# Delta layer: the input projection of two blocks together by seven half products, weights streamed in chunks

**Trace summary.** One profiled execution on the slowest core, in us unless ns is written; L12 is line 12 of the kernel. 1 busy time (PEld: TensorE's weight loads), 2 busy tenths in 40 slices (PEclk: granted clock), 3 DMA queues, 4 the chain that ended last, 5 costly groups with the idle time before them and its releaser, 6 DMA issues. The chain is left out here.

```text
span 3984.7 us, 59814 instructions
## 1 busy us (share of the span) xinstructions
PE 3818.9 (96%) x23330; PEld 2661.0 (67%) x23330; DVE 2603.1 (65%) x4954; ACT 1358.6 (34%) x2905; POOL 921.7 (23%) x542
## 2 busy tenths in 40 slices
PE   8999999999999999998999999998999999999987
PEld 5565565555566666665888888887666665666644
DVE  5565666666677767774566666664356777778885
ACT  1222222222111111112333333333345555666563
POOL 0444344344123333231122222222000000000000
PEclk9999999999999999999999999998999999999999
DMA  7333343342544444335000000003201000000000
GB/s 261 140 133 144 127 146 136 117 148 106 189 155 155 133 146 147 128 108 183 25 25 28 23 28 23 20 18 104 75 25 38 32 19 25 33 19 19 19 3 30
DMA packets 199263, 342.12 MB, mean 86 GB/s; under 512 B 22277, under 2 KB 102474, under 8 KB 198858
## 3 DMA queue, kind: packets, MB, share of 16 engines
q1 hardware_dynamic: 198986, 338.26, 24.3%
HBM read 298.90 MB, written 39.33 MB: 85 GB/s over the span
## 5 line engine op out<-in xcount | busy, mean ns | idle before, releaser
L271 PE MATMUL e_ps<-arena 128*128 128x386 f32 (+1 forms) x1960 | 653.9, 487 | 4.4 <-DMA arena<-l_w_in 1.8
L271 PEld LDWEIGHTS e_ps<-arena 128*128 128x128 f32 x1960 | 364.4, 190 | 249.3 <-issue 18.9
L271 PE MATMUL o_ps<-arena 128*128 128x320 f32 x1624 | 461.4, 435 | 14.8 <-PEq L67 3.9
L1757 PE MATMUL d_ps<-hT_in,arena 128*128 128x128 f32 x3072 | 392.1, 282 | 6.6 <-ACT hT_in L1982 4.6
L271 PEld LDWEIGHTS o_ps<-arena 128*128 128x128 f32 x1624 | 300.9, 191 | 143.8 <-issue 14.7
L1757 PEld LDWEIGHTS d_ps<-hT_in,arena 128*128 128x128 f32 x3072 | 359.2, 193 | 22.2 <-ACT hT_in L1982 5.8
L2728 PE MATMUL s_ps<-s_w_out,arena 128*128 128x512 f32 x512 | 242.8, 612 | 0.0
L2523 PE MATMUL s_ps<-hT_in,arena 128*128 128x128 f32 x2016 | 234.2, 275 | 0.0
L2523 PEld LDWEIGHTS s_ps<-hT_in,arena 128*128 128x128 f32 x2016 | 230.4, 192 | 2.4 <-issue 1.4
L663 PE MATMUL e_ps<-e_w_out,e_gt 128*128 128x512 f32 x512 | 224.3, 596 | 0.0
L1204 PE MATMUL o_ps<-o_w_out,o_gt 128*128 128x512 f32 x512 | 222.3, 592 | 0.0
(11 more groups left out here) (545 smaller groups left out, 6887.2 us busy)
## 6 DMA issues: line engine op xcount, KB each, us to landing
arena<-l_w_in SPq DMA_DIRECT2D x48, 1024.0 KB, 7.8
arena<-l_w_in SPq DMA_DIRECT2D x32, 1040.0 KB, 8.3
xb<-x SPq DMA_DIRECT2D x64, 512.0 KB, 4.7
arena<-l_w_in SPq DMA_DIRECT2D x16, 1544.0 KB, 8.9
arena<-l_w_in SPq DMA_DIRECT2D x16, 1280.0 KB, 7.6
arena<-l_w_in SPq DMA_DIRECT2D x32, 504.0 KB, 6.8
arena<-l_w_in SPq DMA_DIRECT2D x16, 768.0 KB, 7.3
o_scratch<-w_ada SPq DMA_DIRECT2D x16, 768.0 KB
```

Source lines behind the costliest of these rows:

```text
L271: m = pe.matmul(bank[(g + k) % 2][:, 0:self.n], rows[:, kk * P:(kk + 1) * P], cols[:, kk, :], start=(kk == 0 and k in (0, 1, 4)), stop=(kk ...
L1757: m = pe.matmul(bank[c % 2][:, t * P:(t + 1) * P], W_in[:, k, (4 * c + t) * P:(4 * c + t + 1) * P], hT[:, k * P:(k + 1) * P], start=(k == ...
```

**Timings so far.**

| what | us |
|---|---|
| median of three executions | 3992.34 (3987.08 to 3994.43) |
| span of the profiled execution | 3984.7 |
| its PE busy | 3818.9 (96%) |
| its DVE busy | 2603.1 (65%) |
| its ACT busy | 1358.6 (34%) |
| its POOL busy | 921.7 (23%) |

**Reference program.**

```python
h = rmsnorm(x, g_pre) * (1 + scale) + shift
p = h @ w_in                      # of its 3792 columns the delta layer needs 2056
qkv, z, b, a = p[:, :1536], p[:, 1536:2048], p[:, 2048:2052], p[:, 2052:2056]
o = gated_deltanet(qkv, z, b, a, conv_w, a_log, dt_bias, g_norm)

# in gated_deltanet
qkv = jax.nn.silu(causal_conv(qkv, conv_w))          # 4 taps along the rows
...
def step(S, inp):                                    # chunks of 64 rows, in order
    v_new = u_c - einsum('bhck,bhkv->bhcv', w_c, S)
    o = einsum('bhck,bhkv->bhcv', qg_c, S) + einsum('bhij,bhjv->bhiv', attn_c, v_new)
    S = S * gl_c[..., None, None] + einsum('bhck,bhcv->bhkv', kg_c, v_new)
    return S, o
```

**Modification.** The delta layer projects two blocks (a pair m: blocks 2m and 2m+1) together. Rows, the inner dimension and columns are halved, and the four quarters of the result are made from seven products of quarters or their sums, in three groups: q, k, v in two groups of 2 x 384 columns, and z, b, a in one of 2 x 260. A group's product is 12 matmuls of 128x128 (3 units of 4), or 4 matmuls with 260 columns (2 units of 2). A pair has 56 units, 28 of which go into each of two bodies.

- ScalarE copies products 0 and 2 of a group to SBUF, and VectorE adds products 1, 3, 4, 5 and 6 (`combine`), taking turns on two PSUM banks. VectorE and GpSimd make two sums each of the rows.
- The weights' four sums are made by GpSimd in the first 12 blocks of the odd layer (`sum_quarters`), with loads of the four quarters and stores of the sums to DRAM.
- The delta layer keeps no weights. A ring of 6 slots holds one factor each (128 x 1536 values, or 1040), 21 per pair, loaded again for each pair: `load(n)` waits until product n-6 is made. Four slots are loaded during the last pair of the odd layer, before the parts of `mod`.
- The projection runs further ahead: pair 0 and half of pair 1 come ahead of the first body, the bodies of blocks 0 to 12 hold half a pair each. Those of 13, 14 and 15 hold none; the sparse layer's pieces are spread over these three, and its weights are loaded at the end of block 12's body, not at the start of block 14's.
- x is normalised five blocks ahead, not three; `hb` has two slots, `cv` and `zba` have four. The scratch of dynamic DMA is set to 1024.

```diff
+    KINDS = ((0, 0), 3, (1, 0), 0, 1, 2, (1, 1))
+    UNITS = (3, 2, 3)
...
+    def load(self, eng, n):
+
+        group, k = divmod(n, 7)
+        g, slots = group % 3, len(self.ring)
+        w, kind = self.width(g), self.KINDS[k]
+        if n >= slots:
+            eng.wait_ge(*self.made.upto(n - slots))
...
+        dst = self.ring[n % slots][:, 0:4 * w].rearrange("p (k n) -> p k n", k=4)
+        eng.dma_start(dst, src).then_inc(self.ring_in[n % slots].sem, 16)
...
+    def unit(self, pe, bank, n, u):
...
+            pe.wait_ge(self.ring_in[n % len(self.ring)].sem, 16 * (n // len(self.ring) + 1))
+            if k == 0:
+                pe.wait_ge(*(self.added.upto(group - 1, 4) if g else self.hT_ready.upto(m, 2)))
+            if k == 1:
+                pe.wait_ge(*(self.added.upto(group - 1, 5) if g else self.xsum.upto(m, 2)))
+            if k == 2:
+                pe.wait_ge(*self.copied.upto(group, 1))
+            if k == 3:
+                pe.wait_ge(*self.added.upto(group, 1))
+                pe.wait_ge(*self.xdiff.upto(m, 1))
...
+        to, w = bank[(group + k) % 2], self.width(g)
+        rows = (self.a11, self.s2, self.a12, self.s3, self.s1, self.a22, self.s4)[k]
+        cols = self.ring[n % len(self.ring)]
+        opens = k in (0, 1, 4)
+        if g == 1:
+            for kk in (2 * u, 2 * u + 1):
+                made = pe.matmul(to[:, 0:w], rows[:, kk * P:(kk + 1) * P], cols[:, kk * w:(kk + 1) * w],
+                                 start=opens and kk == 0, stop=(kk == 3), skip_group_check=True)
+        else:
+            for kk in range(4):
+                made = pe.matmul(to[:, u * P:(u + 1) * P], cols[:, kk * w + u * P:kk * w + (u + 1) * P],
+                                 rows[:, kk * P:(kk + 1) * P], start=opens and u == 0 and kk == 0, stop=(kk == 3),
+                                 skip_group_check=True)
...
+    def combine(self, dve, bank, group, n):
+
+
+        dve.wait_ge(*self.made.upto(7 * group + (1, 3, 4, 5, 6)[n]))
+        frm = self.frm(bank, group, (1, 3, 4, 5, 6)[n])
+        c12, c21, c22 = self.part(group, 0, 1), self.part(group, 1, 0), self.part(group, 1, 1)
+        if n == 0:
+            dve.wait_ge(*self.copied.upto(group, 1))
+            dve.tensor_tensor(c12, c21, frm, ALU.add).then_inc(*self.added.inc())
...
+            def sum_quarters(i):
+
+                w11, w12, w21, w22 = (quarters[:, n].rearrange("p k c -> p (k c)") for n in range(4))
+                pool.wait_ge(*quarters_in.upto(i))
+                pool.tensor_tensor(w12, w12, w11, ALU.subtract).then_inc(*quarter_part.inc())
...
+RING_AT, RING_SLOTS, RING_EARLY = 14400, 6, 4
...
-            for n in range(16):
-                if n % 4 == 0:
-                    pe.wait_ge(*own.weights(n // 4))
-                project(0, n)
+            for n, u in own.units(0):
+                own.unit(pe, bank, n, u)
...
+            for at, (n, u) in enumerate(own.units(1)[0:28]):
...
-                pieces = list(range(16))
+                m, opening = projected(i)
+                units, pieces = [], []
+                if m:
+                    units = own.units(m)[0:28] if opening else own.units(m)[28:]
+                elif b.last:
                     pieces = ["latent", (1, 0), (1, 1), (2, 0), (2, 1), (2, 2), (2, 3), None, None, "latent", (3, 0), (3, 1),
                               (3, 2), (3, 3)]
                 elif b.last2:
-                    pieces = [None, None, None, (1, 0), (1, 1), (2, 0), (2, 1), (2, 2), (2, 3), (3, 0), (3, 1), (3, 2), (3, 3)]
+                    pieces = [(2, 2), None, (2, 3), None, (3, 0), None, (3, 1)] + [None] * 5 + [(3, 2), (3, 3)]
+                else:
+                    pieces = [None] * 12 + [(1, 0), (1, 1), (2, 0), (2, 1)]
```

More of the change, by code:

```diff
@@ L1017, in odd_layer @@
         orders = {n: sem("order_" + n) for n in ("act", "dve", "pool")}
-        started = [s.start() for s in (S_ready, catT_ready, r_ready, y_made, qkT_made, rot_ready, stored, ada_made, ada_stored)]
+        started = [s.start() for s in (S_ready, catT_ready, r_ready, y_made, qkT_made, rot_ready, stored, ada_made, ada_stored,
+                                       quarters_stored)]
         block = ctx.enter_context(nc.Block())
@@ L1051, in body @@
                 i, r = b.i, b.r
+                summed = rows
                 if not b.last:
                     load_ada(i)
+                if summed:
+                    load_quarters(i)
                 if not b.last_pair:
@@ L1069, in body @@
                     sp.wait_ge(*own.made.upto(2 * BLOCKS - 1))
-                    ahead.load_weights(sp)
+                    sp.wait_ge(*quarters_stored.upto(SUM_BLOCKS - 1))
+                    for n in range(RING_EARLY):
+                        ahead.load(sp, n)
                     sp.wait_ge(ada_stored.sem, 16 * (BLOCKS - 2) + 1)
@@ L1531, in body @@
                         rotate(i + 1, (u + 1) % 4, 4 * b.r + (6 if b.p else 3))
+                    if not (isinstance(i, int) and i >= SUM_BLOCKS):
+                        sum_quarters(i)
                     pool.wait_ge(*lnn_ready.upto(i))
@@ L1556, in delta_layer @@
     seg_d, big_d, lev_d = consts
-    WA = DELTA_W
     with ExitStack() as ctx:
@@ L1565, in sig @@
             return Signal(sem(name), per)
-        W_in, beside = own.W_in, Carve(arena, KT * WA)
-        assert beside(3 * D).shape == mod.rows.shape and beside(D).shape == mod.pre.shape
+        beside = Carve(arena, 4 * D)
         scale_row = sb("scale_row", [P, D])
         shift_row = sb("shift_row", [P, D])
-        hb = sb("hb", [P, D])
-        xss = sb("xss", [P, 1])
-        xrs = sb("xrs", [P, 1])
+        hb = sb("hb", [P, 2, D])
+        second = sb("second", [P, D])
+        row_sums = beside(4, 512)
+        xss = sb("xss", [P, 2])
+        xrs = sb("xrs", [P, 2])
         eps = sb("eps", [P, 1])
-        cv = sb("cv", [P, 2, 12, P + 3])
+        cv_last = sb("cv", [P, 2, 12, P + 3])
+        cv = [beside(12, P + 3) for _ in range(2)] + [cv_last[:, n] for n in range(2)]
+        assert beside.at <= RING_AT
         convw = sb("convw", [P, 4, 12])
-        zba = sb("zba", [P, 2, 520])
+        zba = sb("zba", [P, 4, 520])
         z, ba = zba[:, :, 0:512], zba[:, :, 512:520]
@@ L1643, in delta_layer @@
         xss_ready, hs_ready, h_ready = sig("xss"), sig("hs"), sig("h_ready")
-        hT_made, hT_ready = sig("hT_made", 2), sig("hT_ready", 2)
-        proj_made, proj_ready = sig("proj_made", 5), sig("proj_ready", 5)
+        own.place(sem, hT, second, row_sums, cv, [zba[:, n] for n in range(4)])
         halo_ready, conv_ready, cexp_ready, cln_ready, csig_ready, act_ready = sig("halo"), sig("conv"), sig("cexp"), sig("cln"), sig("csig"), sig("silu")
@@ L1660, in delta_layer, with projected @@
         orders = {n: sem("order_" + n) for n in ("act", "dve", "pool")}
-        started = [s.start() for s in (proj_ready, oa_ready, hT_made, h_stored, oa_stored)]
+        started = [s.start() for s in (oa_ready, oa_stored)]
+        def projected(i):
+            if -1 <= i <= BLOCKS - 4:
+                return (i + 3) // 2, i % 2 == 1
+            return None, None
         def over_pipeline(eng, body):
@@ L1685, in _ @@
                 sp.sem_inc(s, 1)
+            for n in range(RING_EARLY, len(own.ring)):
+                own.load(sp, n)
             with nc.allow_non_contiguous_dma(reason="small tables"):
@@ L1688, in _, with next_rows @@
                     sp.dma_start(dst, src).then_inc(loaded.sem, 16)
[L1689 to L1695, removed]
-            def body(b):
-                if b.i == BLOCKS - 2:
-                    sp.wait_ge(*proj_made.upto(BLOCKS - 1))
-                    sp.wait_ge(h_stored.sem, 16 * BLOCKS + 1)
+            def next_rows(i):
+                if i < BLOCKS:
+                    sp.wait_ge(*hs_ready.upto(i - 2))
+                    own.load_rows(sp, i)
@@ new lines, in store_turned, with follow @@
+            def store_turned(m):
+                for p in range(2):
+                    sp.wait_ge(*own.hT_ready.upto(m, 2 * p + 2))
+                    sp.dma_start(hT_out[2 * m + p], (hT, second)[p][:]).then_inc(h_stored.sem, 16)
+            def follow(m, first, last):
+                for n in range(21 * m + first, 21 * m + last):
+                    if n + len(own.ring) < 21 * BLOCKS // 2:
+                        own.load(sp, n + len(own.ring))
+            next_rows(2)
+            next_rows(3)
@@ new lines, in _ @@
+            store_turned(0)
+            follow(0, 0, 3)
+            next_rows(4)
+            follow(0, 3, 6)
+            next_rows(5)
+            follow(0, 6, 21)
+            store_turned(1)
+            follow(1, 0, 4)
+            next_rows(6)
+            follow(1, 4, 10)
+            def body(b):
+                m, opening = projected(b.i)
+                start = 0 if opening else 10
+                if b.last:
+                    nxt.load_skew(sp)
+                    sp.wait_ge(*nxt.proj_ready.upto(0))
```

(145 more changed lines are left out.)

407 lines of the change are left out of this document (244 added, 163 removed).

**Effect.** The kernel now needs 1.2% more time.

| | before | after |
|---|---|---|
| median, us | 3993.31 (3987.08 to 3994.43) | 4038.23 (4035.64 to 4040.52) |
| span of the profiled execution, us | 3984.7 | 4035.7 |

The changed kernel is slower: its time is 1.0115 of the one before, with a 95% interval of 1.0101 to 1.0129. The two profiled executions differ by 51.0 us.

A forecast was written before the change was run, and what follows sets the result against it. The prediction took TensorE as the bound where the change acts and summed 64 - 13 - 12 - 6 - 1 = 32 us faster, 3960 us, between 3935 and 3998 us; faster by over 0.2% with 0.77.

The forecast's parts named there:

- What bounds it: Where the change acts: TensorE bounds the kernel, busy 99.63 us of 100 from 2100 to 2200 us, VectorE 62.58.
- The gain of 64 us: Delta layer's projection: an eighth of 513.5 us of TensorE time saved at most, 4 us per block, if TensorE stays full.
- 1 us of stall for each of 13 bodies: Bodies with projection: VectorE's steps on the block's chain have less TensorE work to hide them, costing 13 us in all.
- DVE at 75% of a shorter body: Bodies: additions and row sums, some 75 us, lift VectorE from 62% to near 75% of a shorter body.
- The new additions: VectorE: 120 additions from PSUM, about 0.55 us each for 384 columns; with row sums some 75 us, 5 us per block.
- The way to end slower that the prediction named: Two banks alternating, queued behind the chain's steps, stall TensorE about 6 us in each of 13 bodies: 4025 us; slower 0.16.
- The start: First projection: a 786 KB chunk per 12 matmuls asks for 257 GB/s; streaming nearly keeps pace, costing 6 us.
- The tail: Bodies 13 to 15 share the filling work that two had, so more idle time: 12 us more.
- The traffic, hidden in the bodies: Bodies: 15 MB per pair spread over some 100 us, 150 GB/s, and hidden.
- GpSimd's sums in the odd layer, 0 to 2 us: Odd layer: the sums find GpSimd mostly idle and cost 0 to 2 us.

**Why the prediction was wrong.**

The kernel was forecast to gain 32 us, 3960 us, and became 45 us slower by the medians, 4038.2 us. A body is the work on one block. The changed kernel projects a pair of blocks in two bodies, an opening and a closing one, and "the twelve bodies" are those of blocks 1 to 12, six such pairs.

**What bounds it (TensorE, full in every body): right for the kernel before, and it does not carry over.** In the bodies of blocks 1 to 12 TensorE was idle 2.2 us of 662 before, and 57.7 us of 697 after.

**The gain of 64 us, "all on the path as long as PE stays full": mis-sized even by itself.** The kernel before with one of eight inner tiles left out, and nothing given to any other engine, took 3959.0 us against 3994.5: 35 us. The body fell from 55.2 to 52.9 us and not to 51.1. About half of what is missing are waits that TensorE began to have for VectorE's updates of R and T, 0.9 us per body; the other half is that its busy time fell by 3.2 us per body where an eighth is 4.0, for a reason that is not shown. The condition in the sentence was the point to examine, and it was not: the waits of a body's chain came up as soon as 2 us of its TensorE work were gone.

**"1 us of stall for each of 13 bodies": this is the step that failed, by several times.** TensorE's idle time rose by 4.6 us in each of the twelve bodies, and its slower work added 1.5 more. Here are two inverse steps of an opening body after, in VectorE's timeline. The join (the update of R, L2538) of one step is followed by two row sums (L274, L276) and twelve operations of a convolution tap (L2420) before the next join; the second step has one of the new additions (L295) and a tap:

```profile
2261.32 0.41 DVE L2538 TENSOR_TENSOR d_R<-d_R,d_ps 128x256 f32<-128x256 f32 x1
...
2262.04 0.69 DVE L274 TENSOR_TENSOR arena<-d_second 128x512 f32<-128x512 f32 x1
2262.76 1.41 DVE L276 TENSOR_TENSOR arena<-arena,hT_in 128x512 f32<-128x512 f32 x1
2264.10 6.20 DVE L2420 SCALAR_TENSOR_TENSOR d_cT<-d_cv,d_convw,d_cT 128x128 f32<-128x128 f32 x12
...
2270.55 0.41 DVE L2538 TENSOR_TENSOR d_R<-d_R,d_ps 128x256 f32<-128x256 f32 x1
2270.99 0.55 DVE L295 TENSOR_TENSOR arena<-arena,d_ps 128x384 f32<-128x384 f32 x1
2271.46 5.80 DVE L2420 SCALAR_TENSOR_TENSOR d_cT<-d_cv,d_convw,d_cT 128x128 f32<-128x128 f32 x12
...
2277.52 0.41 DVE L2538 TENSOR_TENSOR d_R<-d_R,d_ps 128x256 f32<-128x256 f32 x1
```

TensorE's timeline at the same place shows the waits in brackets, for the row sum and then for the joins that end these two steps:

```profile
2264.32 3.55 PE L232 MATMUL d_ps<-arena 128*128 128x128 f32 x16 [1.76 <-DVE arena L276]
...
2271.10 0.68 PE L2114 MATMUL d_ps<-d_R,d_Lm 64*64 64x64 f32 x16 [0.22 <-DVE d_R L2538]
...
2278.07 1.05 PE L2114 MATMUL d_ps<-d_R,d_Lm 64*64 64x64 f32 x16 [2.14 <-DVE d_R L2538]
```

From join to join VectorE needs 9.2 us in the first step and 7.0 in the second. TensorE holds three projection units in each, about 3.1 us, and its own inverse matmuls, 2 us. In the first step most of the gap shows as the wait for the row sum and as matmuls at a low clock behind it (3.55 us where 2.05 are usual), and only 0.22 us as a wait for the join; in the second it is the 2.14 us for the join. Before, TensorE held two pieces of 2 us each in a step and VectorE had no row sums and no additions: the first of these steps took 6.0 us with both engines busy, a tie. **The main cause of the slowdown is this: in inverse steps VectorE's queue is longer than TensorE's work, so that TensorE waits for the join about four times per pair of bodies (30.3 us from 2020 to 2700 us), and the clock falls with it.** With three of the four taps left out of that queue for 11 of 12 tiles, and everything of the change left in, the kernel took 3971.4 us in place of 4038.2: the twelve bodies went from 696.8 to 647.8 us, TensorE's 30.3 us of waits for the join were gone from them, and its clock went from 0.97 back to 1.00. The waits for the normalised q (13.2 us), for the row sums (10.5) and for ScalarE's R (2.9) stayed as they were; they are the smaller part of the idle time.

The sum for the twelve bodies, by the windows and by the kernel with 7/8 of the matmuls in the old order (634.6 us, TensorE busy 621.3): TensorE's work -38.4 us, the same work at a clock of 0.97, and what else lengthens it, +17.8 us, idle time +55.5 us; together +34.9.

The step argued from average shares, DVE at 75% of a shorter body. VectorE did come to 500.8 of 696.8 us, 72%. The average was right and said nothing, as the work is bunched where the chain needs the engine.

**The new additions: seen, and sized well,** 0.55 us each; the trace has 0.54 to 0.56 for 384 columns. Their length is not the whole cause. With them cut to one column the kernel took 4028.5 us and the twelve bodies 14.4 us less; with the row sums and row differences cut too it took 4014.7 us and the twelve bodies 24.4 us less, 672.4 us, still 10.5 us above the kernel before.

**The way to end slower that the prediction named, stalls of 6 us in 13 bodies and 4025 us: its size was close, its mechanism was not what happened.** It put the stalls on the two banks in alternation between three engines. VectorE's queue behind the chain's own steps, which it also names, is what did it, but at the join and not at the banks. In the changed kernel TensorE hardly waits for an addition. It does so when projection units are pulled forward from the end of the body into the steps: that kernel took 4063.3 us, with the waits moved from the join to the row sums and the additions. This is also why the idle time in the steps can't simply be filled.

**The start, "6 us for streaming": wrong.** The stretch up to the first output tile grew by 24.6 us. Half a pair's projection more, about 32.1 x 7/8 = 28 us of TensorE work, now stands ahead of the first body, and I did not count it as a cost there. Up to the mark that makes the work of four blocks at 7/8, about 112 us, where it was that of three blocks in full, 96 us: 16 us more. The profile's busy time of TensorE from 1858 us on grew by 16.6 us and its idle time by 8.0; the longest single wait is 7.4 us for VectorE's convolution of block 0. The eighth saved does not help there: with 7/8 of the matmuls in the old order this mark stood at 1988.9 us against 1989.1. No wait for a load of the stream shows in this stretch: from 1880 to 1920 us it moved 350 GB/s and TensorE was busy all 40 us.

**The tail, "12 us more": wrong in sign.** The last three bodies took 9.9 us less, 52.1, 51.0 and 49.3 us against 55.2, 55.0 and 52.2. They hold no projection, and still take about 51 us. So this is nearly the length of the chain with little to fill it. In the body of block 13 it is VectorE's queue again: with the three taps left out it fell from 52.1 to 41.3 us, while those of blocks 14 and 15 stood at 47.8 and 49.8. The clock has a share that no run separates, 0.80 to 0.93 in these bodies. The 28 us moved to the start bought only some 10 here. A floor of 51 us could be suspected from the trace before, where the last body took 52.2 us with TensorE idle 6.6 us and a clock of 0.84.

**The traffic, hidden in the bodies: right.** With the ring's loads cut to 16 columns the twelve bodies took 696.78 us, against 696.81.

**GpSimd's sums in the odd layer, 0 to 2 us: right.** ScalarE begins to normalise the first rows of the delta layer at 1858.8 us of the span in both traces.

**What to carry to other kernels.**

Where one engine is full and a chain runs beside it, lay the two lengths side by side for each section of the body before sizing a saving: here a body stopped at 52.9 us beside 55 us of TensorE work, and an expected 4 us per body became 2.3. Then ask of each new operation which wait it stands ahead of in its engine's queue; the mean share of the engine does not tell. Work moved ahead of the first body was paid nearly in full here (24.6 of 28 us), and comes back only if the bodies that lose it were bound by it.

**What the runs showed of the hardware.**

VectorE and GpSimd slow one another down in elementwise work with two inputs in SBUF. One operation of a tap on VectorE took 334 to 1426 ns, with a median of 343, and GpSimd's masked product d_Lm took 1.56 us beside a tap where it takes 0.73 us without one. This is GpSimd's timeline beside the tap of 6.20 us shown above:

```profile
2263.59 1.17 POOL L2666 TENSOR_TENSOR d_Lm<-d_L,d_lev 128x256 f32<-128x256 f32 x1
2264.72 1.31 POOL L282 TENSOR_TENSOR arena<-hT_in,d_second 128x512 f32<-128x512 f32 x1
2265.99 0.78 POOL L2666 TENSOR_TENSOR d_Lm<-d_L,d_lev 128x256 f32<-128x256 f32 x1
2266.73 1.32 POOL L285 TENSOR_TENSOR arena<-hT_in,arena 128x512 f32<-128x512 f32 x1
```

A tap with no GpSimd work beside it took 3.24 us, so 3.0 us of the 6.20 are lost beside the 4.0 us for which GpSimd was busy, from 2264.1 to 2268.05 us. The Trainium skill, page "SBUF — State Buffer", section "SBUF: two separate sides", says that VectorE with two SBUF inputs and a GpSimd operation that reads SBUF hold one shared pair of ports in turn, each for a whole instruction, and that "the other fully blocks". The trace agrees in the main, 3.0 us lost beside 4.0 us of GpSimd's work. With the row differences on GpSimd cut to four columns a first tap fell from 6.19 to 4.16 us.

TensorE's clock fell although no wait in the twelve bodies was longer than 2.1 us. Right after a wait the matmuls ran slower, and a group of 16 took 3.37 us where the same group takes 2.05 a little later (TensorE's timeline of the changed kernel):

```profile
2161.89 0.94 PE L2114 MATMUL d_ps<-d_R,d_Lm 64*64 64x64 f32 x16 [2.14 <-DVE d_R L2538]
2162.76 3.37 PE L232 MATMUL d_ps<-arena 128*128 128x128 f32 x16
...
2169.70 2.05 PE L232 MATMUL d_ps<-arena 128*128 128x128 f32 x16
```

While TensorE waited, from 2159.76 to 2161.89 us, the granted clock was 1.00; in the 3.4 us behind the wait it was 0.54, so for most of them the lower of the two levels, 1.2 GHz, and at 2169 us it was 1.00 again. The kernel before had a clock of 1.00 through all twelve bodies. In the changed kernel 55.5 us more of idle time came with 17.8 us of slower work. That is no fixed price of a wait: with 27.4 us of idle time in the twelve bodies (taps left out) the clock stayed at 1.00, and with 82.3 us (more units in the steps) it was 0.99.

What stays open: a pair of bodies takes 116.1 us in the changed kernel and 105.8 in the old order with 7/8 of the matmuls. With all new elementwise work narrow it takes 112.1, and how the 6.3 us that are left divide between the fewer units in the steps, the hand-offs and the clock no run separated. One part can be seen in the traces. The second of the taps behind a join took 3.24 us before and takes 5.80 now, in the kernel with all new work narrow too. GpSimd's two gating products (d_sgz and d_gz), old work, ran mostly while VectorE waited for TensorE before and run beside this tap now. No run moved them.
